# An expert loop on one core: gate/up as one feature quarter per column strip, and blocks turned by VectorE instead of TensorE

**Profile.** One profiled execution on the slowest core, in us unless ns is written; L12 is line 12 of the kernel. 1 busy time (PEld: TensorE's weight loads), 2 busy tenths in 40 slices (PEclk: granted clock), 3 DMA queues, 4 the chain that ended last, 5 costly groups with the idle time before them and its releaser, 6 DMA issues.

```text
span 2092.6 us, 40370 instructions
## 1 busy us (share of the span) xinstructions
PE 2026.6 (97%) x17044; PEld 1201.8 (57%) x17044; DVE 425.8 (20%) x1129; ACT 323.0 (15%) x852; POOL 115.4 (6%) x215
## 2 busy tenths in 40 slices
PE   8998999999999999899999999999999999999996
PEld 6776677777777778567777443343434343434332
DVE  1234365210000132437431300000000000000001
ACT  2243221110000123522211110000101000001010
POOL 2210121000000010120000000000000000000000
PEclk9999999999999999999999999999999999999998
DMA  8852653334333364453333699999999999999996
GB/s 321 301 197 97 209 183 142 141 121 141 136 126 141 118 222 154 150 202 132 116 122 121 259 419 404 414 384 417 378 421 392 409 392 408 390 409 390 408 396 258
DMA packets 98441, 551.25 MB, mean 263 GB/s; under 512 B 12992, under 2 KB 29408, under 8 KB 39520
## 3 DMA queue, kind: packets, MB, share of 16 engines
q1 hardware_dynamic: 84144, 492.75, 60.5%
q0 software_dynamic: 12112, 48.93, 6.6%
q10 hardware_dynamic: 2016, 7.08, 0.9%
HBM read 532.84 MB, written 22.13 MB: 265 GB/s over the span
## 4 chain that ended last, share of the span: by engine, by line
PE 52%; issue 43%; DVE 2%; ACT 1%; DMA 1%; POOL 1%; POOLq 0%; DVEq 0%; SPq 0%
PE bank L463 41%; PE bank L594 3%; PE bank L624 1%; PE bank L649 1%; ACT phase_region L1216 1%; PE bank L841 1%; PE bank L711 1%; PE bank L733 1%; PE bank L777 0%; DVE phase_region L1612 0%; POOL xn L1193 0%; PE bank L637 0%; PE bank L482 0%; PE bank L474 0%; PE bank L563 0%
## 5 line engine op out<-in xcount | busy, mean ns | idle before, releaser
L982 PE MATMUL bank<-wring,phase_region 128*32 128x512 f32 (+2 forms) x9728 | 871.1, 519 | 3.0 <-DMA wring<-in_wstream 2.0
L463 PE MATMUL bank<-xn,wring 128*128 128x288 f32 x2496 | 643.6, 418 | 5.7 <-DVE phase_region L1612 3.6
L982 PEld LDWEIGHTS bank<-wring,phase_region 128*32 128x32 f32 x9728 | 311.5, 110 | 557.4 <-issue 510.3
L463 PEld LDWEIGHTS bank<-xn,wring 128*128 128x128 f32 x2496 | 481.5, 195 | 148.3 <-issue 10.9
L1216 ACT ACTIVATE phase_region<-bank 128x384 f32<-128x384 f32 (+14 forms) x244 | 87.9, 442 | 420.2 <-PE bank L947 205.3
L463 PE MATMUL bank<-phase_region,wring 128*128 128x288 f32 x608 | 148.2, 407 | 3.1 <-DVE mark L1540 2.5
L463 PEld LDWEIGHTS bank<-phase_region,wring 128*128 128x128 f32 x608 | 115.3, 190 | 36.0 <-DVE mark L1540 3.4
L2085 DVE TENSOR_TENSOR tmp<-phase_region,bank 128x512 f32<-128x512 f32 x32 | 22.0, 687 | 531.5 <-PE bank L982 531.5
L1494 ACT ACTIVATE phase_region<-bank 128x512 f32<-128x512 f32 (+1 forms) x48 | 25.2, 543 | 524.7 <-PE bank L982 524.7
L2098 DVE COPY phase_region<-bank 32x256 f32<-32x256 f32 x32 | 13.4, 420 | 297.5 <-PE bank L982 297.2
L594 PE MATMUL bank<-pages,wring 128*64 128x128 f32 (+1 forms) x1024 | 58.9, 276 | 0.0
(11 more groups left out here) (332 smaller groups left out, 1145.7 us busy)
## 6 DMA issues: line engine op xcount, KB each, us to landing
wring<-in_wstream SPq DMA_DIRECT2D x449, 1024.0 KB, 7.7
pages<-in_cmp_pages POOLq DMA_DIRECT2D x64, 128.0 KB, 3.7
pages<-in_cmp_pages SPq DMA_DIRECT2D x64, 128.0 KB, 3.6
pages<-in_slc_pages SPq DMA_DIRECT2D x64, 128.0 KB, 4.6
pages<-in_slc_pages POOLq DMA_DIRECT2D x64, 128.0 KB, 4.6
out_win_keep<-in_win_rows POOLq DMA_DIRECT2D x2, 4064.0 KB, 26.1
y_rows<-phase_region ACTq DMA_DIRECT2D x18, 384.0 KB, 8.1
pages<-in_win_kT POOLq DMA_DIRECT2D x4, 1024.0 KB, 5.3
```

Of the source, the lines that this page charges most:

```text
L463: mm = nc.tensor.matmul(ps[:, 0:width], wb, rhs(k), start=(k == 0), stop=(k == n - 1))
L982: mm = nc.tensor.matmul(ps[QT * q:QT * q + QT, 0:n], lhsT, w, start=start, stop=stop)
```

**Timings so far.**

| | before |
|---|---|
| time, median of 3 (lowest to highest) | 2087.87 us (2085.74 to 2093.57) |
| span of the profiled execution | 2092.6 us |
| TensorE matmul busy | 2026.6 us (97%) |
| VectorE, ScalarE, GpSimd busy | 425.8, 323.0, 115.4 us |
| matmuls of the expert loop (line 982) | 871.1 us busy, x9728 |
| first of these matmuls | at 1171.66 us of the span |
| mean granted TensorE clock | 0.983 of full speed |

**Task.**

```python
def moe_swiglu(h, router, w_gate, w_up, w_down):
    logits = jnp.einsum('btd,de->bte', h, router).astype(jnp.float32)
    top_v, top_i = lax.top_k(logits, TOP_K)
    gate = jax.nn.softmax(top_v, axis=-1)
    combine = jnp.einsum('btk,btke->bte', gate, jax.nn.one_hot(top_i, N_EXPERTS, dtype=jnp.float32))
    out = jnp.zeros(h.shape, jnp.float32)
    for e in range(N_EXPERTS):
        he = jax.nn.silu(h @ w_gate[e]) * (h @ w_up[e])
        out = out + combine[..., e:e + 1] * (he @ w_down[e])
    return out.astype(h.dtype)
```

**Change tried.** In each half of gate and up (2048, then 1536 features) a strip takes one quarter of the half's features for one group of 32 tokens, so that a bank holds 32 tokens by four quarters; where a quarter crosses the edge of a slot the matmul is cut in two. VectorE turns silu(gate)*up in blocks of 32x32 straight into the operand of the down product, whose weight rows are reordered on the host to match. The token rows are stored in quarters; GpSimd fetches 128 quarter rows per group of 32 tokens, and VectorE turns those too. The table of which token is in which slot is scattered to HBM once ahead of the loop and read back, in place of three matmuls per pass. The result rows are cleared (17 stores of 96 rows, from the first layer's feed-forward block) where 10 stores stood ahead of the loop. A slot is released with the matmul after the last that reads it.

```diff
...
-GU_A = [[(0, 0), (1, 0), (2, 0), (0, 1)], [(1, 1), (2, 1), (0, 2), (1, 2)], [(2, 2), (0, 3), (1, 3), (2, 3)]]
-GU_B = [[(0, 4), (1, 4), (2, 4), (0, 5)], [(1, 5), (2, 5), (0, 6), (1, 6)]]
-GU_LAST = (2, 6)
...
-TURN_AT = 20
...
+GU_WIDTH = (F_A // 4, F_B // 4)
+HALF_ROUNDS = 3
+LOOP_KEYS = [("gu", 3 * half + t, part) for half in range(2) for part in range(2) for t in range(3)] + [("dn", 0), ("dn", 1)]
+LOOP_USE = {key: u for u, key in enumerate(LOOP_KEYS)}
+KT_A = F_A // P
+ROW_COLS = 3 * (MAX_PASSES + 2)
+BLANKS = 16 * (MAX_PASSES + 1)
...
-            def slot_tokens():
...
-            def turn_rows():
...
+                    met = [-1]
+                    due = [w_free[(PRE_SLOTS - 1) % RING]]
...
+                    def strip(ps, q, out0, n, lhsT, col, start, stop, last):
                         s, o = divmod(col, SLOTF)
-                        assert o + n <= SLOTF and s in (slot[0], slot[0] + 1)
-                        release = None
-                        if s != slot[0]:
-                            slot[0] = s
+                        assert o + n <= SLOTF and s <= met[0] + 1
+                        if s > met[0]:
+                            met[0] = s
                             pe.wait_ge(w_full[(PRE_SLOTS + s) % RING],
                                        i * (16 * EXP_SLOTS // RING) + 16 * ((PRE_SLOTS + s) // RING + 1))
-                            release = w_free[(PRE_SLOTS + s - 1) % RING]
                         a = ((PRE_SLOTS + s) % RING) * SLOTF + o
-                        return wring[:, a:a + n], release
-                    def quad(ps, q, n, lhsT, col, start, stop):
-                        w, release = wcols(col, n)
-                        mm = nc.tensor.matmul(ps[QT * q:QT * q + QT, 0:n], lhsT, w, start=start, stop=stop)
-                        if release is not None:
-                            mm.then_inc(release, 1)
+                        mm = nc.tensor.matmul(ps[QT * q:QT * q + QT, out0:out0 + n], lhsT, wring[:, a:a + n], start=start, stop=stop)
+                        if due[0] is not None:
+                            mm.then_inc(due[0], 1)
+                            due[0] = None
+                        if last and o + n == SLOTF:
+                            due[0] = w_free[(PRE_SLOTS + s) % RING]
                         return mm
-                    def gate_up(rounds, first, at_col, chunk0, width, last):
+                    def gate_up(half):
+                        width = GU_WIDTH[half]
                         banks = {}
                         for k in range(KD):
                             for part in range(2):
-                                c0 = at_col + (2 * k + part) * width
-                                for r, units in enumerate(rounds):
-                                    key = ("gu", first + r, part)
+                                c0 = half * 2 * KD * F_A + (2 * k + part) * 4 * width
+                                for t in range(3):
+                                    key = ("gu", 3 * half + t, part)
                                     if k == 0:
-                                        banks[key] = pbank(key)
+                                        banks[key] = loop_take(key)
                                     ps, done = banks[key]
-                                    for q, (t, c) in enumerate(units):
-                                        mm = quad(ps, q, FCH, xe[:, k, QT * t:QT * t + QT], c0 + (c - chunk0) * FCH,
-                                                  k == 0, k == KD - 1)
+                                    for q in range(4):
+                                        col = c0 + q * width
+                                        cut = min(width, SLOTF - col % SLOTF)
+                                        x = xe[:, t, QT * k:QT * k + QT]
+                                        mm = strip(ps, q, 0, cut, x, col, k == 0, k == KD - 1 and cut == width, t == 2)
+                                        if cut < width:
+                                            mm = strip(ps, q, cut, width - cut, x, col + cut, False, k == KD - 1, t == 2)
                                     if k == KD - 1:
                                         mm.then_inc(done, 1)
...
-                    def to_features(r, cols):
-                        ps, done = pbank(("ht", r))
-                        pe.wait_ge(*released(("gu", r, 1), i))
-                        for j in range(cols // P):
-                            mm = nc.tensor.transpose(ps[:, j * P:(j + 1) * P], hq[r][:, j * P:(j + 1) * P], ident)
-                        mm.then_inc(done, 1)
-                    use_of[("xe", 2)] = base + MOE_USES - 1
-                    pe.wait_ge(*released(("xe", 2), i, 1))
-                    gate_up(GU_A, 0, 0, 0, F_A, None)
-                    gate_up(GU_B, 3, 2 * KD * F_A, 4, F_B, GU_LAST)
-                    for r in range(6):
-                        to_features(r, FCH if r < 5 else P)
-                    pe.wait_ge(S["pick_ready"], i + 2)
-                    slot_tokens()
-                    psA, doneA = pbank(("dn", 0))
-                    psB, doneB = pbank(("dn", 1))
+                    pe.wait_ge(S["xe_ready"], i + 1)
+                    gate_up(0)
+                    gate_up(1)
+                    psA, doneA = loop_take(("dn", 0))
+                    psB, doneB = loop_take(("dn", 1))
                     for k in range(NFE):
-                        if k in HE_FROM:
-                            pe.wait_ge(*released(("ht", HE_FROM[k]), i))
-                        if k == TURN_AT:
-                            pe.wait_ge(S["xrow_in"], i * 16 + 16)
-                            turn_rows()
+                        if k in (0, KT_A):
+                            pe.wait_ge(S["he_ready"], i * 6 + (3 if k == 0 else 6))
                         c0 = 2 * KD * FE + k * D
                         for q, (t, n0) in enumerate(DN_A):
-                            mm = quad(psA, q, 512, he[:, k, QT * t:QT * t + QT], c0 + n0, k == 0, k == NFE - 1)
+                            mm = strip(psA, q, 0, 512, he[:, t, QT * k:QT * k + QT], c0 + n0, k == 0, k == NFE - 1, False)
                         if k == NFE - 1:
                             mm.then_inc(doneA, 1)
                         for q, (t, n0) in enumerate(DN_B):
-                            mm = quad(psB, q, 256, he[:, k, QT * t:QT * t + QT], c0 + n0, k == 0, k == NFE - 1)
+                            mm = strip(psB, q, 0, 256, he[:, t, QT * k:QT * k + QT], c0 + n0, k == 0, k == NFE - 1, q == 3)
                         if k == NFE - 1:
                             mm.then_inc(doneB, 1)
...
+                if l == 0:
+                    nc.gpsimd.memset(blank, 0.0).then_inc(S["blank_ready"], 1)
...
+                last = nc.gpsimd.tensor_copy(xq[0:n, tt, :].rearrange("p (q b i) -> p q b i", q=4, i=QT),
+                                             xtok[0:n, tt, :].rearrange("p (b q i) -> p q b i", q=4, i=QT))
+            last.then_inc(S["xq_ready"], 1)
+            pool.wait_ge(S["xq_ready"], 1)
+            for tt, (t0, n) in enumerate(TILES):
+                pool.dma_start(tok_rows[t0:t0 + n, :], xq[0:n, tt, :]).then_inc(S["rows_out"], 16)
             pool.wait_ge(S["rows_out"], 48)
-            pool.wait_ge(S["table_ready"], 1)
+            pool.wait_ge(S["rows_of_zero"], 1)
+            pool.dma_start(tok_of, rows_of[0:QT, :]).then_inc(S["rows_zero"], 16)
+            pool.wait_ge(S["rows_zero"], 16)
+            pool.wait_ge(S["rows_ready"], 1)
+            for j in range(2):
+                for tt, (t0, n) in enumerate(TILES):
+                    pool.indirect_dma_start(tok_of.rearrange("p s -> (p s) ()"), bass.IndirectOffsetOnAxis(ap=scat[0:n, 3 * j + tt:3 * j + tt + 1], axis=0),
+                                            C("tok_row", n)[:, tt:tt + 1], None).then_inc(S["scattered"], 16)
+            pool.wait_ge(S["scattered"], 6 * 16)
+            for q in range(4):
+                pool.dma_start(rows_of[QT * q:QT * q + QT, :], tok_of).then_inc(S["rows_of_in"], 16)
...
+                    pool.wait_ge(S["idx_ready"], i + 1)
                     nc.gpsimd.tensor_tensor(turn[0:1, 1:2], turn[0:1, 0:1], turn[0:1, 0:1], ALU.add).then_inc(S["turn_ready"], 1)
-                    pool.indirect_dma_start(xrow[0:CAP, :], None, tok_rows, bass.IndirectOffsetOnAxis(ap=slot_tok[0:CAP, 0:1], axis=0))\
-                        .then_inc(S["xrow_in"], 16)
...
+                    for t in range(3):
+                        pool.indirect_dma_start(xrow[:, t, :], None, quarter_rows, bass.IndirectOffsetOnAxis(ap=slot_row[:, t:t + 1], axis=0))\
+                            .then_inc(S["xrow_in"], 16)
...
+                    act.wait_ge(S["blank_ready"], 1)
+                    for s in range(MAX_PASSES + 1):
+                        act.dma_start(y_rows[s * CAP:(s + 1) * CAP, :], blank[0:CAP, :]).then_inc(S["y_rows_out"], 16)
...
```

(182 more changed lines are left out.)

59 lines of the change are left out of this document (17 added, 42 removed).

**Effect.** The kernel now needs 1.5% less time.

The kernel takes 2058.06 us (median, 2053.78 to 2062.83) against 2086.8 us before (2085.58 to 2093.57): 28.7 us less (four executions of each), ratio 0.985 with a 95% interval of 0.983 to 0.987. The profiled execution's span went from 2092.6 to 2060.8 us.

The account below looks back on a forecast made before the run. The prediction took TensorE, with no idle time inside a 112.32 us pass, to bound the loop. Its terms, 30 - 2 - 4 + 2 = 26 us faster, gave 2062 us, from 2053 to 2077.

Parts of the forecast that it names:

- main cause: Expert loop: 3.76 us of transposes and token lookup leave TensorE in each of eight passes, 30 us gained in all.
- VectorE hides the turning: Between loop stages: mostly idle VectorE turns first-half features while the second half runs, so no new wait; no size given.
- The cuts at slot edges: Gate, up and down matmuls: a few more per pass, put at 0.2 us a pass, 2 us lost in all.
- The weight stream: Expert loop's weight loads: must rise from 397 to about 410 GB/s, 424 reached before; 4 us more allowed as loss.
- Clearing the result rows earlier: Loop's start: takes stores away where the weight stream is behind, perhaps 2 us gained.
- The way to a slower kernel: Expert loop: slot table delays VectorE and stream stays at 385 GB/s; pass 115.8 us, about 2116 us; slower given 0.06.
- the first risk: Loop's start: the slot table's copies, stores, scatters and loads delay VectorE's first products; no separate size given.

**Why the prediction was right.**

The forecast was 2062 us, 26 us faster; measured were 2058 us, 28.7 us faster. It was right in its main cause. That the sum came so close is luck in part: several smaller terms were off, and two losses that I had not seen took 7.5 us back.

**The main cause: a pass of the expert loop is TensorE's time, and 3.98 us of it went.** I had said that the 21 feature transposes, three lookups and eight row transposes hold 3.76 us of a 112.32 us pass with no idle time around, and that taking them off TensorE shortens the pass by as much. After the change a pass is 108.34 us. With the same number of transposes and lookups put back on TensorE, idle work that nothing reads, the kernel took 1.001 times (0.999 to 1.003) the time of before, and a pass 112.36 us. Eight passes are 31.8 us; I had said 30. Put back, the instructions held 3.68 us by their rows and made the pass 4.02 us longer, so a pass gives some 0.3 us more than these rows show; why is open.

**VectorE hides the turning.** I said that no new wait would arise, since the first half's features are turned while the second half runs. The steady pass shows it: TensorE's matmuls follow one another without a break. A block transpose of 128x512 takes VectorE 0.71 us, and the three of a half run between products, 0.71 and 0.65 us in turn after the first:

```profile
1316.64 0.69 DVE L2046 TENSOR_TENSOR tmp<-phase_region,bank 128x512 f32<-128x512 f32 x1 [37.69 <-PE bank L971]
1317.36 0.71 DVE L2048 STREAM_TRANSPOSE phase_region<-tmp 128x512 f32<-128x512 f32 x1
```

**The cuts at slot edges: allowed 2 us, cost about 1.** A pass has 24 more matmuls through them. Where the old transposes are put back, the stretch from the row transposes to the next feature transposes can be compared with the kernel before: 82.80 against 82.69 us, so 0.11 us a pass, where I had put 0.2. The stage also lost its sixteen rounds of four narrow matmuls, so this is the net of both.

**The weight stream: allowed 4 us, cost about 1.** I feared the stream at 410 of 424 GB/s. It now runs at 415, and its DMA engines are busy all the time, yet with half the bytes a steady pass took the same 108.34 us. The last pass lost: 109.54 us, and 108.34 with half the bytes. Whether the stream also has a share in the fifth pass, below, is not shown.

**Clearing the result rows earlier: 2 us hoped for, 3.35 got.** The first pass lost 3.7 us over the later ones before and 0.4 after, and 0.4 with half the weight traffic too. With the ten stores put back ahead of the loop the first pass took 114.45 us instead of 108.70, with TensorE waiting for weights.

**Not foreseen: two new losses of 7.5 us together.** First, the fifth pass takes 4.55 us longer than the rest. TensorE has 2.6 us without instructions there, at the loop's back edge (the branch back to its start), and then a lower clock: granted 0.67 of full speed from 1606 to 1610 us, so in part the lower of its two levels. The variants part the two losses: where the clock stayed at 1.00 behind the idle time (1.35, 1.68 and 2.22 us of it in three of them) the pass lost 1.6, 1.9 and 2.5 us; where it fell (2.35 us of idle in one, granted 0.66 from 1605 to 1609 us, and the changed kernel) it lost 4.3 and 4.55. So some 2 us of the 4.55 are the clock's. Unrolled by eight instead of four, so that the branch is not taken, the fifth pass took 108.34 us. With half the weight traffic 1.68 us of idle were left, so the busy DMA engines alone are not the cause. The Trainium skill's page "Runtime: NRT & Kernel Launch", section "Instruction fetch mechanics", says that a taken branch outside the fetched pages costs an instruction fetch before the engine goes on. The 2.6 us of the changed kernel agree with that, though no row shows the fetch itself; but the kernel before took the same branch without a loss (112.32 us), which the runs do not explain.

Second, the stretch from the last norm to the first expert matmul grew by 2.96 us. GpSimd now copies the token rows (3.02 us), and beside these copies three small operations of VectorE took 1.40 us instead of 0.62, the next 1.02 instead of 0.15. TensorE waited 1.44 us for them instead of 0.65, and the gather behind took 8.85 us instead of 5.60, at a granted clock of 0.51 and 0.50 over its first six us, the lower level, where the kernel before had 1.00. (Some 1 us came back, as TensorE no longer waits for ScalarE ahead of the first expert matmul, 0.99 us before.) With the copies held back VectorE was as quick as before and the wait 0.65 us; the gather still took 7.23 us, at a clock of 0.61 to start with. So the copies' share in VectorE's delay is shown; what makes the clock fall is not. The Trainium skill's page "SBUF — State Buffer", section "Who interferes with whom", lists tensor_scalar, which these operations of VectorE are, among those that can block on the port that VectorE and GpSimd share, when their operands allow the mode that uses it. The trace agrees, 1.40 us beside the copies and 0.61 without them; in which mode they ran it does not show.

**The sum.** I had 30 - 2 - 4 + 2 = 26 us. The profiled executions show 31.8 (the cuts within it) - 1.2 for the last pass + 3.35 - 7.5, and 0.8 lost behind the loop: 25.7 us. The 28.7 us of the medians hold some 3 us more that no stage explains; the stretch ahead of the router, which alone moved by 6 us between executions of the same code, is large enough for it.

The way to a slower kernel that I had named, about 2116 us, needed two things: that the slot table's chain of stores, scatters and loads delays VectorE's first products, and that the stream falls to 385 GB/s. Neither came: the table landed at 1189.5 us and was needed at 1208.3, and the stream ran at 415 GB/s. With the copies held back the table landed 46 us behind the first expert matmul instead of 21; it was late and the first pass took 2.7 us more. So the first risk was real, but small by itself.

**What to carry to other kernels.**

Where an engine's timeline has no idle time, expect the instructions that leave it to be worth their time, as long as what takes them over has slack in the same stage (here 3.76 us by the rows, 3.98 measured); test the sum by putting idle copies of them back. A transfer that shows its engines fully busy can still be off the path, as here at 415 GB/s: halve the bytes and see whether the period moves. Count the period pass by pass, for a loop of constant work shows its odd passes (first, back edge, last) at once, while the total hides them behind a few us of chance in other stages.

**What was not expected of the hardware.**

- TensorE's back edge: 1.4 to 2.6 us without instructions in the changed kernel and the four variants that take it, with 1.6 to 4.55 us added to that pass, the larger losses where the granted clock fell behind it; none in the loop before the change.
- The three stores of the token rows kept GpSimd waiting 3.9 us ahead of the weight stream of the loop, and 13.2 us beside it.
- One and the same stretch of code, 1141 us long, ended 6 us apart between executions (1140.68 and 1146.76 us). One stage of it, the gate and up matmuls of the first layer, took 170.96 us in the kernel before and in all five variants, and 174.01 in the changed kernel's profile, with a granted clock of 0.51 in its first 7 us where the kernel before had 1.00.
